# Scores of the cached keys: one product of the page and one sum by head, where eight fused multiply-and-sum operations stood

## The diff under test

For each key page, the eight fused operations (a product of 128 columns summed into one column) become one product over all 1,024 columns, written back into the page, a wait on a new semaphore for that product, and one sum over the columns of each of the 8 heads. The signal that the page is used comes after the sum. To make room for the new semaphore, the weight stream's counter `sp_step` goes, and its increments go to `pool_step`; neither is waited on.

```diff
-          ... acc0_free acc1_free pool_step sp_step prod_made ...
-          fs_in fs_vb fs_scaled fs_rk fs_new fs_stored own_made own_ps""".split()
+          ... acc0_free acc1_free pool_step prod_made ...
+          fs_in fs_vb fs_scaled fs_rk fs_new fs_stored own_made own_ps key_prod""".split()
...
                 sp.wait_ge(S["lo_made"], n + 1)
-                sp.sem_inc(S["sp_step"], 1)
+                sp.sem_inc(S["pool_step"], 1)
...
                     dve.wait_ge(page_in[s], fills * 16)
-                    for i in range(H_F):
-                        head = page[:, s, i * P:(i + 1) * P]
-                        last = V.tensor_tensor_reduce(out=head, in0=head, in1=qbc[:, i * P:(i + 1) * P], scale=1.0, scalar=0.0,
-                                                      op0=ALU.mult, op1=ALU.add, accum_out=sc8[:, p, i:i + 1])
+                    V.tensor_tensor(page[:, s, :], page[:, s, :], qbc[:, :], ALU.mult).then_inc(S["key_prod"], 1)
+                    dve.wait_ge(S["key_prod"], line(slot, NPG, p + 1))
+                    last = V.tensor_reduce(sc8[:, p, :], page[:, s, :].rearrange("s (h d) -> s h d", h=H_F), axis=AX.X, op=ALU.add)
                     last.then_inc(S["page_used"], 1)
```

More of the change, by code:

```diff
@@ L334, in layer_kernel @@
           lnv_ps lnstd_made x1_made x1_hi_made x1_lo_made r_res g_made g_hi_made g_lo_made scaled x1_act_made
-          yT_ps y_tok y8_tok acc0_free acc1_free pool_step sp_step prod_made new_ps new_made pmax_made pmaxT_ps pmax8_made pmaxS_ps sx_made exp_made pp_made           t_of r_kb_ps rvS_made rqz_made logf_stored
-          fs_in fs_vb fs_scaled fs_rk fs_new fs_stored own_made own_ps""".split()
+          yT_ps y_tok y8_tok acc0_free acc1_free pool_step prod_made new_ps new_made pmax_made pmaxT_ps pmax8_made pmaxS_ps sx_made exp_made pp_made           t_of r_kb_ps rvS_made rqz_made logf_stored
+          fs_in fs_vb fs_scaled fs_rk fs_new fs_stored own_made own_ps key_prod""".split()
         S = {n: sem(n) for n in names}
```

## The program it belongs to

```python
k_past = cache_k[l][page_table].reshape(dec_b, past_len, H_F, D_F)     # 8 tokens, 8 pages x 128 slots, 8 heads, 128
...
s_past = jnp.einsum('bqhd,bkhd->bhqk', q, k_past).astype(jnp.float32)
s_new = jnp.einsum('bqhd,bkhd->bhqk', q, k_new).astype(jnp.float32)
sc = jnp.concatenate([s_past, s_new], axis=-1) * (D_F ** -0.5) + c_q[..., None] - c_t[:, :, None, :]
...
p = jax.nn.softmax(sc, axis=-1).astype(v_new.dtype)
return jnp.einsum('bhqk,bkhd->bqhd', p[..., :p_len], v_past) + ...
```

## Baseline

| what | value |
|---|---|
| median of 3 executions | 1876.62 us (1871.02 to 1876.92) |
| profiled execution: its own time, its span | 1879.57 us, 1878.0 us |
| PE busy | 1769.4 us (94%) |
| DVE busy | 1024.0 us (55%) |
| ACT busy | 767.8 us (41%) |
| stretch of the key pages (first and last start) | 210.6 to 715.9 us |
| GpSimd's waits for the key operations, page loads | 241.7 us, 47 times |
| DVE's waits for the high part of a chunk, 210 to 720 us | 161.0 us, 80 times |

### Its profile

One profiled execution on the slowest core, in us unless ns is written; L12 is line 12 of the kernel. 1 busy time (PEld: TensorE's weight loads), 2 busy tenths in 40 slices (PEclk: granted clock), 3 DMA queues, 4 the chain that ended last, 5 costly groups with the idle time before them and its releaser, 6 DMA issues.

```text
span 1878.0 us, 39915 instructions
## 1 busy us (share of the span) xinstructions
PE 1769.4 (94%) x14755; PEld 1713.2 (91%) x14755; DVE 1024.0 (55%) x2082; ACT 767.8 (41%) x903; POOL 163.1 (9%) x276
## 2 busy tenths in 40 slices
PE   6999999899889998999879999999999999999996
PEld 5999999888788887899879999999999999999995
DVE  6443675865655664475655565555444444445554
ACT  4453434323433333243354455554333444444333
POOL 4331001111111110000000000000000000000000
PEclk9999999999899998999989999999999999999998
DMA  6555677787889896655435677886555655555551
GB/s 204 162 147 167 218 249 235 260 280 250 274 300 351 304 309 215 190 170 189 151 117 177 194 248 255 265 281 213 180 184 178 186 180 182 183 181 168 184 174 47
DMA packets 318131, 394.50 MB, mean 210 GB/s; under 512 B 14361, under 2 KB 291097, under 8 KB 317657
## 3 DMA queue, kind: packets, MB, share of 16 engines
q1 hardware_dynamic: 286832, 287.48, 48.8%
q0 software_dynamic: 30864, 105.79, 16.2%
q10 hardware_dynamic: 352, 0.12, 0.0%
HBM read 379.50 MB, written 13.84 MB: 209 GB/s over the span
## 4 chain that ended last, share of the span: by engine, by line
PE 72%; DVE 8%; issue 7%; DMA 6%; ACT 4%; POOLq 2%; POOL 1%; ACTq 0%; DVEq 0%; SPq 0%
PE acc L531 22%; PE acc L532 22%; PE acc L536 22%; DMA raw<-in_w 2%; DVE wlo L462 2%; DMA page<-in_cache_v 2%; POOLq L1674 2%; ACT whi L457 2%; PE X L657 2%; DVE page L1294 1%; PE X L838 1%; DVE stateF L1614 1%; ACT stateF L1120 0%; ACT L457 0%; DVE uT L1555 0%
## 5 line engine op out<-in xcount | busy, mean ns | idle before, releaser
L462 DVE TENSOR_TENSOR wlo<-raw,whi 128x1024 fp32r<-128x1024 f32 (+1 forms) x552 | 660.6, 1204 | 684.3 <-ACT whi L457 677.8
L457 ACT ACTIVATE whi<-raw 128x1024 fp32r<-128x1024 f32 (+1 forms) x552 | 567.2, 1037 | 688.0 <-PE acc L536 645.3
L531 PE MATMUL acc<-x_hi,whi 128*128 128x264 f32 x1664 | 416.0, 287 | 19.8 <-ACT whi L457 11.7
L532 PE MATMUL acc<-x_lo,whi 128*128 128x264 f32 x1664 | 413.4, 285 | 0.0
L531 PE MATMUL acc<-hT_hi,whi 128*128 128x264 f32 x1408 | 368.6, 298 | 1.1 <-POOL hT_lo L1670 1.1
L532 PE MATMUL acc<-hT_lo,whi 128*128 128x264 f32 x1408 | 357.3, 289 | 0.0
L531 PEld LDWEIGHTS acc<-x_hi,whi 128*128 128x128 f32 x1664 | 316.1, 190 | 22.1 <-ACT whi L457 13.0
L532 PEld LDWEIGHTS acc<-x_lo,whi 128*128 128x128 f32 x1664 | 316.4, 190 | 0.0
L531 PEld LDWEIGHTS acc<-hT_hi,whi 128*128 128x128 f32 x1408 | 273.2, 194 | 15.7 <-issue 11.7
L532 PEld LDWEIGHTS acc<-hT_lo,whi 128*128 128x128 f32 x1408 | 273.7, 194 | 0.2
L536 PE MATMUL acc<-x_hi,wlo 128*128 128x264 f32 x1664 | 236.9, 286 | 0.1
(11 more groups left out here) (326 smaller groups left out, 1576.6 us busy)
## 6 DMA issues: line engine op xcount, KB each, us to landing
raw<-in_w SPq DMA_DIRECT2D x256, 512.0 KB, 3.7
raw<-in_w_in SPq DMA_DIRECT2D x176, 512.0 KB, 4.8
page<-in_cache_k POOLq DMA_DIRECT2D x64, 512.0 KB, 5.9
page<-in_cache_v POOLq DMA_DIRECT2D x64, 512.0 KB, 5.8
raw<-in_w_out SPq DMA_DIRECT2D x32, 512.0 KB, 4.3
raw<-in_w_pg SPq DMA_DIRECT2D x32, 512.0 KB, 3.4
stateS<-in_state_ret POOLq DMA_DIRECT2D x8, 1024.0 KB, 9.4
raw<-in_w_ret_proj SPq DMA_DIRECT2D x16, 512.0 KB, 4.7
```

Source lines behind the costliest of these rows:

```text
L457: nc.scalar.activation(slot_of(whi, s)[:, 0:k, :], raw[:, s, 0:k, :], ACT.Copy).then_inc(S["hi_made"], 1)
L462: nc.vector.tensor_tensor(slot_of(wlo, s)[:, 0:k, :], raw[:, s, 0:k, :], slot_of(whi, s)[:, 0:k, :].bitcast(F32), ALU.subtract).then_inc(S ...
L531: mm(backward(acc[c.acc][:, m, 0:T]), w, backward(xh[:, c.kt0 + t, :]), start=c.first and t == 0, stop=False)
L532: mm(backward(acc[c.acc][:, m, 0:T]), w, backward(xl[:, c.kt0 + t, :]), start=False, stop=False)
```

## On the chip

Run time went up by 0.92%.

The changed kernel takes 1892.65 us (median of six executions, 1890.59 to 1897.22) against 1876.77 us for the kernel before, measured beside it (six executions, 1871.02 to 1879.35): a ratio of 1.0092, with a 95% interval from 1.0072 to 1.0112. It is 15.9 us slower.

What follows compares the result with a forecast made beforehand. PE was taken to bound the kernel; 11 exposures of 0.65 us (7 us) plus perhaps 3 us made 10 us, a forecast of 1886 us, range 1877 to 1896 us, with a 0.65 chance of slower by over 0.3%.

Steps and rivals of the forecast that it cites:

- The cost of a page: On DVE, product plus sum over 1,024 columns take about 2.4 us a key page, 0.65 us more, some 42 us over 64.
- Most of it doesn't count: Of some 42 us more DVE work over 64 pages, most falls into DVE's waits for the next chunk.
- The two handovers: PE's waits for value pages (6) and spread probabilities (5), each behind a key page: 11 exposures of 0.65 us, 7 us.
- The term that was too small: Two key pages back to back ahead of a load, and places where PE now just arrives in time: perhaps 3 us.
- The strongest way to the other side: PE's waits absorb the delay, value pages being late for the transfers' sake; stays at 1877 us; within 0.3% chance 0.28.

## Afterwards

### Why the prediction was right

The main cause of the 15.9 us is that a key page takes DVE 0.70 us longer: two passes over 1,024 columns, 2.40 us from the page's start to the next operation, where eight fused passes over 128 columns took 1.70 us. With each head's sum cut to 44 of 128 columns, so that the page again took 1.70 us and everything else of the change stayed, the kernel took 1875.97 us, a ratio of 0.9995 (0.9984 to 1.0006) to the kernel before.

**The cost of a page.** The prediction sized the product by another product of 1,024 columns and the sum by a maximum over 512, and gave 2.4 us a page, 0.65 us more, 42 us of DVE in all. Measured: 2.40 us a page, and DVE's busy time rose from 1024.0 to 1064.7 us, 40.7 us. Up to the next operation's start the page before was 1.70 us and not 1.78, since that operation starts 0.08 us before the last record of the page ends; so the difference is 0.70 us. The Trainium skill, "VectorE: DVE Perf Modes" (the part on mode 1×, and the clock under Specifications), says that this mode, which also takes fp32, gives one result a cycle at 0.96 GHz; that makes 1.04 ns a result, an estimate from the page's figures. The traces agree: from 352 columns (0.520 us, the mean of the shortened sums) to 1,024 (1.220 us) a sum takes 1.04 ns more for each column, and the product over 1,024 columns takes as long as the sum (1.219 us).

**Most of it doesn't count.** The prediction let most of the 42 us fall into the idle time in which DVE waits for the next chunk. That held: of 40.7 us more work, 11.6 us reached the end in the one pair of executions that was profiled.

**The two handovers.** The prediction put 0.65 us on each of 11 waits of PE that end with a key page, 7 us. Measured in the pair of traces, PE's waits for value pages rose by 3.0 us (9.9 to 12.9) and those for the spread probabilities by 3.6 us (4.5 to 8.1): 6.6 us. For the spread probabilities the size holds wait by wait: four of five grew by 0.7 us, the fifth by 0.9. For the value pages it holds only in the sum, in part by luck: five of six waits grew by 0.3 to 1.75 us and one fell by 0.9. Both handovers were also tried. With DVE's softmax pieces put ahead of the key page, the changed kernel took 1877.3 us, but the kernel before in that order took 1867.6 us, so the distance shrank from 15.9 to 9.7 us. With the page freed as soon as before the change, and the longer DVE work left, the kernel took 1886.0 us, 8.0 us above the kernel before (0.3 to 0.7%, so 5 to 13 us).

**The term that was too small.** The prediction allowed 3 us for "a place or two where PE now just arrives in time" and for two pages ahead of one load. The places were more: the wait for the spread maximum, also a softmax piece behind a key page, came five times instead of once and rose by 4.2 us (2.1 to 6.3), and three other handovers rose by 1.4, 0.7 and 0.6 us. Four of those five waits are new and 0.7 to 0.8 us long: places where PE just arrived in time before, the kind that the prediction named and counted too low. That is 6.9 us where 3 were allowed. The sum of all is 13.5 us of waits, and 12.0 us of idle time on PE.

**From 11.6 to 15.9 us.** The profiled pair differs by 11.6 us, at a granted clock of 0.976 in both. The other executions differ more: the changed kernel's six list clocks of 0.973 to 0.976, and its time goes with them, 1890.59 us at 0.976 and 1897.22 us at 0.973; 27 later executions of the kernel before have a median of 0.978. So the other 4 us or so of the measured difference go with a lower granted clock, for which the prediction has no term. An estimate fits: among the 27, those at 0.977 took 1878.8 us on average and those at 0.980 took 1876.4 us, and at that rate the 0.0035 between the medians (0.9745 for the changed kernel) is about 3 us. The lower clock goes with the longer page: with the sum cut to 44 columns the median clock was 0.9795 in ten executions. Through which of PE's waits wasn't isolated. Added up, the forecast of 10 us became 15.9: 0.4 us less from the two handovers, 3.9 us more from the small term, 1.9 us less because PE's other idle and busy time shrank, and 4.3 us more that go with the clock; all but the last come from one profiled execution of each kernel, so this is rough.

**The strongest way to the other side** was that PE's waits absorb the delay because value pages are late for the transfers' sake. They didn't: with the product in a buffer of its own and the page freed right after it, 1.2 us earlier than in the changed kernel, PE's wait for value pages fell from 12.9 to 7.2 us and the time to 1881.75 us. The moment of release, not the transfers alone, sets when those pages come.

How the loss splits between the places is known only roughly, since the runs' intervals are 0.1 to 0.2% (2 to 4 us) to either side, the order helps the kernel before as well, and the split depends on which remedy is taken first. With the order first, about 6 us went through the order of the softmax pieces (15.9 to 9.7 us of distance) and 4 to 5 us through the later release (1877.3 to 1873.0 us when the page was freed as before). With the release first it is about 8 us through the release (15.9 to 8.0 us) and 2 to 3 us through the order (8.0 to 5.4 us). Either way about 5 us are left in single handovers that neither remedy touches; there PE's waits are 4.8 us above those of the kernel before in the same order.

### What to carry to other kernels

Fewer instructions aren't fewer passes. A fused multiply-and-sum reads its data once and paid 0.08 us a time over the rate of 1.04 ns a column (0.213 us for 128 columns), while splitting it into a product and a sum costs a second pass of 1.04 ns a column and a fixed 0.27 us a page (2.40 us less two passes over 1,024 columns). So the split can win only where the pieces are so short that what the eight fixed costs save, 0.64 - 0.27 = 0.37 us, outweighs the second pass: for eight pieces below about 45 columns each (an estimate, if the fixed costs are the same for shorter pieces; no run has them).

Where an engine with idle time gets slower, price each handover behind the changed work rather than the total: what stands behind it in the engine's own order, and which buffer its end frees. And try the order: putting the pieces that the bounding engine waits for ahead of the work that nobody waits for at once (with the first key page moved by one position) took 10 us (0.9947, 0.9927 to 0.9966) off the kernel before.

### What the runs showed that was not expected

A wait of PE can cost more than its length, and its length alone doesn't decide whether it does. Here is the same wait for a value page in two kernels, in stretches of 4 us; the columns are busy us and instructions of PE, weight load, DVE, ACT and GpSimd, then the granted clock, the DMA share and GB/s. The changed kernel, where PE waited 2.08 us until 654.38 us:

```profile
648.00:652.00 4.00, 4.00 (x45) 3.64 (x44) 2.04 (x2) 1.06 (x1) 1.59 (x3) 1.00 1.05 371
652.00:656.00 4.00, 1.92 (x22) 1.18 (x21) 2.99 (x4) 1.55 (x2) 0.53 (x1) 0.79 1.04 398
656.00:660.00 4.00, 4.00 (x39) 3.70 (x38) 0.00 (x0) 0.39 (x1) 0.53 (x1) 0.79 1.01 363
```

With the page freed right after the product, where the wait was 1.07 us:

```profile
644.00:648.00 4.00, 2.93 (x36) 2.50 (x35) 3.42 (x4) 1.56 (x2) 0.60 (x2) 1.00 1.05 389
648.00:652.00 4.00, 4.00 (x44) 3.64 (x44) 1.23 (x2) 1.03 (x1) 0.99 (x2) 1.00 1.07 374
```

After the longer wait the granted clock shows a mean of 0.79, between its levels of 2.4 and 1.2 GHz, in two stretches; after the shorter one it stayed at 1.00. In the first case the projection's matmuls behind the wait started every 0.22 us until 657.50 us and every 0.12 us from 657.72 us on, so the value page's product and the ten matmuls behind it took 3.34 us here, where they took 1.87 us at the next value page: some 1.5 us on top of the wait of 2.08 us.

But a longer wait isn't always followed by a lower clock. In the changed kernel PE waited 2.66 and 2.44 us for value pages, until 528.94 and 591.07 us, and the clock stayed at 1.00; it fell behind a wait of 1.74 us that ended at 629.45 us:

```profile
528.00:532.00 4.00, 3.06 (x36) 2.84 (x37) 1.52 (x3) 0.00 (x0) 1.06 (x2) 1.00 1.03 365
...
628.00:632.00 4.00, 2.55 (x26) 2.33 (x27) 4.00 (x7) 0.81 (x1) 1.06 (x2) 0.80 0.57 158
632.00:636.00 4.00, 4.00 (x29) 4.00 (x28) 2.23 (x3) 1.06 (x1) 0.53 (x1) 0.77 0.98 347
```

In the second kernel, too, PE waited 2.06 us for DVE until 606.83 us, and the clock stayed at 1.00. What else must come together isn't shown here. Over the span, PE's busy time in the second kernel is 1762.7 us against 1769.0 us for the same 14,755 matmuls, at a granted clock of 0.980 against 0.976. So of the 10.1 us between the two spans (1889.6 and 1879.5 us), 6.3 us are faster matmuls and 3.8 us less idle time. That the shorter value-page waits are what kept the clock up in that run is not shown: no run varies them alone.
